# A modulated encoder layer on 8 cores: the first two projection pieces opened by chunks, the first one from rows not yet normalised

## The diff under test

The rows' four transfers are spread between the modulation tiles (ROWS_BEFORE). The first piece is multiplied by rows that are scaled but neither normalised nor shifted. The squares are made meanwhile; the token's root and the shift's product with the weights are applied to the first piece's result afterwards (first_shift, first_rows, scaled_values). Then each chunk is normalised, scaled and shifted into HS anew, and the second piece is also made chunk by chunk, in PG and PM. The stream brings later pieces earlier and modulation tiles 8 to 23 later. The queries' turn goes through PV after six of eight terms and not through PM after four; two of the states come a piece or a unit later; the last gate piece's low half may be made a piece earlier, and low halves may run three pieces ahead at OT0_AT; the first up product is taken to SBUF ahead of the low halves.

```diff
-ADA_PE = (0, 1, 2, 3, 4, 5, 7)
-STREAM = [("ada", 0), ("w", 0)] + [("ada", e) for e in range(1, 8)] + [("w", 1)] + [("ada", e) for e in range(8, 11)]
-STREAM += [("w", 2)] + [("ada", e) for e in range(11, 14)] + [("w", 3), ("ada", 14), ("ada", 15), ("w", 4), ("w", 5), ("ada", 16), ("w", 6)]
-STREAM += [("w", 7), ("ada", 17), ("ada", 18), ("w", 8), ("ada", 19), ("w", 9), ("ada", 20), ("w", 10), ("ada", 21), ("w", 11)]
-STREAM += [("ada", 22)] + [("w", n) for n in range(12, 17)] + [("ada", 23)] + [("w", n) for n in range(17, 20)]
+ADA_PE = (0, 1, 3, 5, 6, 7)
+STREAM = [("ada", 0), ("w", 0)] + [("ada", e) for e in range(1, 8)] + [("w", 1), ("w", 2), ("ada", 8), ("w", 3), ("ada", 9), ("w", 4)]
+STREAM += [("w", 5), ("ada", 10), ("w", 6), ("w", 7), ("ada", 11), ("ada", 12), ("w", 8), ("ada", 13), ("ada", 14), ("w", 9)]
+STREAM += [("ada", 15), ("ada", 16), ("w", 10), ("ada", 17), ("w", 11), ("ada", 18), ("w", 12), ("ada", 19), ("w", 13), ("w", 14)]
+STREAM += [("w", 15), ("ada", 20), ("w", 16), ("ada", 21), ("w", 17), ("ada", 22), ("ada", 23), ("w", 18), ("w", 19)]
+ROWS_BEFORE = {("ada", 0): 0, ("ada", 2): 1, ("ada", 4): 2, ("ada", 5): 3}
 STREAM += [("w", n) for n in range(20, NP)]
...
-    _at, _k = _free.pop(0)
+    _at, _k = _free.pop(next(n for n, f in enumerate(_free) if _e[0] == "w" or f[1] not in SPREAD))
...
-LOW_AT = [P_OUT[0] if n in P_UP[1:3] else min(a + 1, n) for n, a in enumerate(SPLIT_AT)]
+LOW_AT = [P_OUT[0] if n in P_UP[1:3] else a if n == P_GATE[-1] else min(a + 1, n) for n, a in enumerate(SPLIT_AT)]
...
-ST_AT = [(P_F[1], 2), (P_F[2], 2), (P_F[3], 2), (P_GK0, 0), (P_GV0, 7), (P_GV1, 7)]
+ST_AT = [(P_F[1], 2), (P_F[2], 2), (P_F[3], 2), (P_GK0, 0), (P_GK1, 0), (P_HQ[0], 0)]
...
-    return 3 if p in P_PR[:-1] else 0 if p == P_PR[-1] else 2 if p == P_NQ[0] or p >= NA_AT + NA_STEPS - 2 else 0
+    return 3 if p in P_PR[:-1] or p == OT0_AT else 0 if p == P_PR[-1] else 2 if p == P_NQ[0] or p >= NA_AT + NA_STEPS - 2 else 0
...
+        SQ_OF = ((0, 1), (2, 3), (1, 3), (2, 3))
...
+        SECOND = [[PG[:, 0:HALF], PG[:, HALF:T], PM[:, 0:HALF], PM[:, HALF:T]][u // 2][:, u % 2 * 256:u % 2 * 256 + 256] for u in range(8)]
...
+                if e in ROWS_BEFORE:
+                    j = ROWS_BEFORE[e]
+                    sp.dma_start(XT[:, 2 * j:2 * j + 2, :], xt[:, 2 * j:2 * j + 2, :]).then_inc(x_ld[j], 16)
...
+                        split_product(to[:, 0:w], terms[0:6], ends=False)
                         pe.wait_ge(nqtok_ready, 2)
-                        turn("nq", [NQTOK[:, n * P:(n + 1) * P] for n in range(4)])
-                        last = split_product(to[:, 0:w], terms[4:], begins=False)
+                        for n in range(4):
+                            last = pe.transpose(PV[:, n * P:(n + 1) * P], NQTOK[:, n * P:(n + 1) * P], IDENT)
+                        last.then_inc(pm_done, 1)
+                        last = split_product(to[:, 0:w], terms[6:], begins=False)
                     else:
...
-                if part_of == "lo_w":
+                    pe.wait_ge(h_hi, p * KD + k + 1)
+                    if p == 0:
+                        pe.wait_ge(first_hi, 1)
+                    if p or k >= 4:
+                        pe.wait_ge(hi_done, p + 1)
+                if part_of == "lo_w" and p == 0:
                     pe.wait_ge(first_lo, k // 4 + 1)
+                if part_of == "lo_w" and p:
+                    weights(p)
                 if part_of == "lo_h":
-                    pe.wait_ge(h_lo, k + 1)
+                    pe.wait_ge(h_lo, p * KD + k + 1)
                 for u in range(8):
-                    pos, to = PIECES[0]["units"][u][1], FIRST[u]
+                    if p and k == 0 and part_of == "hi" and u == 4:
+                        pe.wait_ge(row_read, 3)
+                        for h in range(2):
+                            pe.matmul(PM[:, h * HALF:(h + 1) * HALF], ONES, ZERO[:, :], start=True, stop=False)
+                    pos = PIECES[p]["units"][u][1]
                     c = slice(pos * P, pos * P + P)
                     end = part_of == "lo_h" and k == KD - 1
-                    last = pe.matmul(to, HS[:, KD + k if part_of == "lo_h" else k, c], w, start=False, stop=(end and u % 2 == 1))
+                    last = pe.matmul(to[u], HS[:, KD + k if part_of == "lo_h" else k, c], w, start=False, stop=(end and u % 2 == 1))
                     if end:
                         last.then_inc(unit_done, 1)
+                if p == 0 and part_of == "lo_h":
+                    pe.sem_inc(first_used, 1)
...
+            def square_sums():
+                for h in range(2):
+                    pe.wait_ge(sq_pair, 7 + h)
+                    pe.matmul(PG[:, h * HALF:(h + 1) * HALF], ONES, SQ[0][:, h * HALF:(h + 1) * HALF], start=True, stop=True
+                              ).then_inc(sq_used, 1)
+            def first_shift():
+                pe.wait_ge(row_in, 1)
+                pe.wait_ge(sum_read, len(ADA_PE))
+                for m in range(2):
+                    for k in range(KD):
+                        g, c = slice(NLR * (k % 4), NLR * (k % 4) + NLR), (k * 256, k * 256 + 256)
+                        w = part(LO, slot_of(0), *c) if m else high_cols(0, *c)
+                        last = pe.matmul(PM[g, HALF + 256:T], SHR0[:, k, :], w.bitcast(F32), start=(m == 0 and k < 4),
+                                         stop=(m == 1 and k >= 4))
+                last.then_inc(row_sum, 1)
+            def first_rows():
+                pe.wait_ge(rstd1, 2)
+                for n in range(8):
+                    pe.matmul(PM[:, 8 + n:9 + n], RSTD[:, n * P:(n + 1) * P], IDENT[:, 0:1], start=True, stop=True)
+                pe.wait_ge(row_read, 1)
+                pe.matmul(PM[:, HALF:HALF + 256], PICKS0[:, :], SHROWS0[:, :], start=True, stop=True).then_inc(row_sum, 1)
...
-            for j in range(4):
-                for h in range(2):
-                    if j == 3 or h == 0:
-                        pe.wait_ge(sq_pair, j + 1 + (h if j == 3 else 0))
-                    last = pe.matmul(PG[:, h * HALF:(h + 1) * HALF], ONES, SQ[2 * j][:, h * HALF:(h + 1) * HALF], start=(j == 0),
-                                     stop=(j == 3))
-                    if j == 3:
-                        last.then_inc(sq_used, 1)
             modulation_sums(0)
             modulation_columns(0)
-            for _ in range(3):
-                pe.matmul(BANK[0][:, 0:256], ONES, ZERO[:, 0:256], start=False, stop=False)
-            modulation_sums(1)
             for k in range(KD):
-                first_products(k, "hi")
-                if k + 1 in ADA_PE:
+                chunk_products(0, k, "hi")
+                if k == 0:
+                    modulation_sums(1)
+                if k in (2, 5, 6):
                     modulation_columns(k + 1)
-                first_products(k, "lo_w")
-                if k + 2 in ADA_PE:
-                    modulation_sums(k + 2)
-                first_products(k, "lo_h")
+                chunk_products(0, k, "lo_w")
+                if k == 0:
+                    modulation_columns(1)
+                if k == KD - 1:
+                    first_shift()
+                chunk_products(0, k, "lo_h")
+                if k == 1:
+                    modulation_sums(3)
+                if k == 4:
+                    modulation_sums(5)
+                    modulation_columns(5)
+                    square_sums()
+                    modulation_sums(6)
+                if k == 5:
+                    modulation_sums(7)
             pe.wait_ge(mod_read, len(ADA_PE))
+            first_rows()
+            for h in range(2):
+                pe.matmul(PG[:, h * HALF:(h + 1) * HALF], ONES, ZERO[:, :], start=True, stop=False)
+            for k in range(KD):
+                chunk_products(1, k, "hi")
+                chunk_products(1, k, "lo_w")
+                chunk_products(1, k, "lo_h")
...
-            for k in range(KD - 1):
-                if k % 2 == 0:
-                    act.wait_ge(x_ld[k // 2], 16)
-                F(SQ[k][:, :], XT[:, k, :], ACT.Square).then_inc(sq_ready, 1)
-            for h in range(2):
-                c = slice(h * HALF, (h + 1) * HALF)
-                act.wait_ge(sq_used, h + 1)
-                step(F(RSTD[:, c], PG[:, c], ACT.Ln, bias=EP[:, 0:1], scale=1.0 / D))
-            act.sem_inc(pg_free, 1)
-            for h in range(2):
-                c = slice(h * HALF, (h + 1) * HALF)
-                F(RSTD[:, c], RSTD[:, c], ACT.Exp, scale=-0.5).then_inc(rstd1, 1)
+            def squares(j):
+                act.wait_ge(x_ld[j], 16)
+                if j >= 2:
+                    act.wait_ge(sq_pair, 2 * j - 2)
+                for k in range(2):
+                    F(SQ[SQ_OF[j][k]][:, :], XT[:, 2 * j + k, :], ACT.Square).then_inc(sq_ready, 1)
+            def token_roots():
+                for h in range(2):
+                    c = slice(h * HALF, (h + 1) * HALF)
```

(249 more changed lines are left out.)

12 lines of the change are left out of this document (3 added, 9 removed).

## What the kernel has to compute

```python
mod = silu(c) @ w_ada + b_ada                       # w_ada 1024 x 6144, one vector for all tokens
shift1, scale1, gate1, shift2, scale2, gate2 = split(mod, 6)
h = rmsnorm(x, norm1_w) * (1.0 + scale1) + shift1   # x: 1024 tokens x 1024
p = h @ w_in                                        # all three mixers' inputs and gates
o_na, o_gla, o_hg = neighborhood_attention(...), gla_branch(...), hgrn2_branch(...)
merged = g_na * (o_na @ w_proj_na) + g_gla * (o_gla @ w_proj_gla) + g_hg * (o_hg @ w_proj_hgrn)
x = x + gate1 * (merged @ w_out)
h = rmsnorm(x, norm2_w) * (1.0 + scale2) + shift2
x = x + gate2 * ((silu(h @ w_ffn_gate) * (h @ w_ffn_up)) @ w_ffn_down)
return rmsnorm(x, final_norm_w)
```

## The kernel as it stood

| stretch, us | TensorE busy | VectorE busy | ScalarE busy | DMA, GB/s |
|---|---|---|---|---|
| 0 to 10 | 5.22 | 2.06 | 5.22 | 187 |
| 10 to 20 | 7.33 | 5.45 | 6.10 | 323 |
| 20 to 30 | 8.02 | 6.03 | 5.67 | 350 |
| 30 to 40 | 10.00 | 8.45 | 7.46 | 345 |
| 40 to 50 | 10.00 | 7.68 | 5.57 | 289 |
| 50 to 60 | 9.54 | 8.52 | 9.11 | 182 |
| 62 to 88 | 25.54 | 19.57 | 12.28 | 225 |
| 88 to 100 | 12.00 | 6.71 | 4.80 | 264 |
| 100 to 115 | 15.00 | 13.99 | 4.47 | 70 |
| 115 to 130 | 15.00 | 13.99 | 6.54 | 150 |
| 350 to 450 | 96.35 | 72.79 | 71.33 | 290 |
| 450 to 561 | 102.84 | 93.95 | 81.96 | 281 |
| whole span 560.9 | 534.2 | 405.2 | 328.3 | 209 |

### One profiled run, no edit

One profiled execution on the slowest core, in us unless ns is written; L12 is line 12 of the kernel. 1 busy time (PEld: TensorE's weight loads), 2 busy tenths in 40 slices (PEclk: granted clock), 3 DMA queues, 4 the chain that ended last, 5 costly groups with the idle time before them and its releaser, 6 DMA issues.

```text
span 560.9 us, 9599 instructions; the slowest of 8 cores (556.1 to 560.9 us)
## 1 busy us (share of the span) xinstructions
PE 534.2 (95%) x3820; PEld 474.4 (85%) x3820; DVE 405.2 (72%) x632; ACT 328.3 (59%) x431; POOL 30.1 (5%) x32
## 2 busy tenths in 40 slices
PE   6699999999999999989999999999999999999995
PEld 4278898888858998988999899788988778999995
DVE  3587965999784663786565944766879478999894
ACT  5576733342225832754736336777995268888861
POOL 0000000000000000001556300000000000000000
PEclk9999999999999999999999999999999999999999
DMA  8996777241241506408822228996887999999931
GB/s 220 345 344 209 240 230 280 91 160 37 76 152 51 211 1 201 175 1 229 301 76 76 76 76 233 338 312 222 286 289 241 335 355 351 345 341 344 343 137 37
DMA packets 28323, 117.37 MB, mean 209 GB/s; under 512 B 2152, under 2 KB 14328, under 8 KB 16120
## 3 DMA queue, kind: packets, MB, share of 16 engines
q1 hardware_dynamic: 28280, 116.77, 61.9%
HBM read 116.23 MB, written 0.53 MB: 208 GB/s over the span
## 4 chain that ended last, share of the span: by engine, by line
PE 61%; DVE 12%; ACT 12%; DMA 10%; issue 4%; SPq 1%; ACTq 0%; DVEq 0%
PE BANK L621 42%; DMA RAW<-in_stream 10%; PE PG L640 4%; ACT HI L1019 3%; DVE LO L567 3%; PE PM L785 2%; PE PG L798 2%; PE PG L842 2%; DVE XB L1579 2%; PE PG L815 1%; PE BANK L695 1%; ACT XT L1055 1%; ACT HS L1052 1%; DVE HS L1424 1%; DVE PX L1491 1%
## 5 line engine op out<-in xcount | busy, mean ns | idle before, releaser
L567 DVE TENSOR_TENSOR LO<-RAW,HI 128x2048 fp32r<-128x2048 f32 (+1 forms) x73 | 162.2, 2231 | 29.6 <-ACT HI L1019 28.1
L621 PE MATMUL BANK<-HI,HS 128*128 128x256 f32 x880 | 162.2, 286 | 1.8 <-DVE LO L567 1.4
L1019 ACT ACTIVATE HI<-RAW 128x2048 fp32r<-128x2048 f32 x72 | 136.0, 1893 | 29.5 <-DMA RAW<-in_stream 20.3
L621 PEld LDWEIGHTS BANK<-HI,HS 128*128 128x128 f32 x880 | 136.7, 191 | 4.8 <-issue 2.4
L621 PE MATMUL BANK<-LO,HS 128*128 128x256 f32 x440 | 124.4, 283 | 0.0
L621 PE MATMUL BANK<-HS,HI 128*128 128x512 f32 (+1 forms) x384 | 110.7, 366 | 1.2 <-DVE LO L567 1.2
L621 PEld LDWEIGHTS BANK<-LO,HS 128*128 128x128 f32 x440 | 84.1, 191 | 0.0
L621 PEld LDWEIGHTS BANK<-HS,HI 128*128 128x128 f32 x384 | 69.7, 188 | 11.8 <-DVE LO L567 1.4
L621 PE MATMUL BANK<-HS,LO 128*128 128x512 f32 (+1 forms) x192 | 69.6, 362 | 0.0
L1375 DVE CUSTOM_DVE_ANT_0 RAW<-RAW,CB 128x1024 f32<-128x1024 f32 x34 | 41.6, 1225 | 16.8 <-DMA RAW<-in_stream 15.7
L621 PE MATMUL BANK<-HI,H2H 128*128 128x256 f32 x168 | 48.5, 289 | 0.7 <-DVE H2L L1707 0.7
(11 more groups left out here) (304 smaller groups left out, 808.1 us busy)
## 6 DMA issues: line engine op xcount, KB each, us to landing
RAW<-in_stream SPq DMA_DIRECT2D x100, 1024.0 KB, 12.1
XT<-in_xt SPq DMA_DIRECT2D x4, 1024.0 KB, 12.2
BIAS<-in_bias SPq DMA_DIRECT2D x8, 320.0 KB, 8.3
RAW<-in_stream SPq DMA_DIRECT2D x2, 512.0 KB, 5.6
G<-gate_rows SPq DMA_DIRECT2D x2, 512.0 KB, 6.0
CSTG<-in_cst SPq DMA_DIRECT2D x1, 640.0 KB, 5.6
XO<-in_xo SPq DMA_DIRECT2D x1, 512.0 KB, 11.9
NF<-in_nfin SPq DMA_DIRECT2D x1, 512.0 KB, 11.9
```

Source lines behind the costliest of these rows:

```text
L567: ins = engine.tensor_tensor(part(LO, k, *c), part(RAW, k, *c), high_cols(p, *c).bitcast(F32), ALU.subtract)
L621: last = pe.matmul(to, l, r, start=(begins and k == 0 and m == 0), stop=(ends and k == n - 1 and m == 2))
L1019: F(high_cols(p, 0, width), part(RAW, k, 0, width), ACT.Copy).then_inc(hi_done, 1)
```

## Forecast, written ahead of the run

TensorE was taken to set the pace, after an opening spent waiting for supply. 3 us from the opening and 2 us from later waits gave 562.55 - 5 = 557.5 us, range 554 to 562.

## Timing with the edit

New time over old: 1.063, so slower.

The changed kernel takes 598.41 us (median of 4 runs, 597.07 to 618.62) against 562.42 us; ratio 1.063, 95% interval 1.060 to 1.066. Measured once more beside the experiments it took 591.44 us against 563.87 us, ratio 1.048, 1.046 to 1.050. Runs in which some cores ran at a lower clock than the others are left out of the ratios but not of the medians, which would be at most 0.8 us lower without them, but for one where the single runs are given.

What follows compares the result with a forecast made beforehand.

Steps and rivals of the forecast that it cites:

- a side risk: 100 to 115 us, VectorE 93% busy: half of six moved tiles' 17 us becomes TensorE waiting, 566 us; slower 0.11.
- The early start: Opening: products begin after one MB of rows instead of four, at about 17 us instead of 29.5.
- the pace after it: First piece: modulation tile 7 still near 47 us, last two chunks end near 57 instead of 62.7, 6 us at most.
- The additions: Opening's path: added work less one sum and its columns (1.4 us), together some 3 us, so the opening gains 3.
- Shift products: Opening: 16 products added on the path, 1.07 us, as a modulation sum of the same shape.
- rows and columns: Opening: eight one-column products and a row product added on the path, about 1 us.
- four fills: Opening: four fills of 512 columns added on the path, about 0.5 us each, 2 us.
- The late orders: After the opening: reach perhaps half of waits for low halves (2.6), queries' tokens (1.0), two states (about 1): 2 us.

Runs made afterwards that it cites:

- The late reorderings alone: Kernel before with only the queries' turn through PV, two states later, low halves earlier and the first up product ahead of them: 561.20 us against 564.32.
- the late tiles alone: Kernel before, own opening, with the changed stream order and places of modulation tiles from the second piece on: 588.46 us against 563.87.

## Review

### Why the prediction was wrong

The forecast was 557.5 us, 5 us faster, with slower at 11%. Measured: 598.4 us against 562.4, and 591.4 against 563.9 when taken again, 27.6 us slower. The main cause is the new order of the modulation tiles in the stream and on VectorE, which was meant only to make room for the new opening. Put alone into the kernel before, it took 588.5 us against 563.9: 24.6 of the 27.6 us. The late reorderings alone gave 3.1 us (561.2 against 564.3, on another chip). If the parts add up, which no run shows, 27.6 - 24.6 + 3.1 = 6.1 us of loss are left for the new opening.

- **The moved tiles were priced as VectorE's work only, and as a side risk.** The prediction put nothing for them into its sum. It feared them where VectorE is 93% busy, from 100 to 115 us, and gave that 566 us and a small chance. Right suspect, wrong mechanism, place and size. A modulation tile also holds one of four stream slots: the next transfer in that slot is issued only when VectorE has summed the tile, and the queue issues what stands behind it later still. With tiles 8 to 13 gone from the second piece, twelve instead of nine tiles are summed from 100 to 290 us. In the changed kernel the chain there runs tile sum, 7.8 us of transfer, tile sum, 5.1 us, and later 6.6, 4.8 and 8.2 us of transfer in turn, with VectorE idle meanwhile. TensorE stops where such a transfer is the last thing ahead of the gate keys or of a low half: 20.2 us from 190 to 300 us with the tiles alone, 3.6 in the kernel before, and at 0.50 after these stops some 7.7 us more are lost (an estimate from the windows). With tile 8 taken into an idle time of VectorE the changed kernel took 584.6 and 586.0 us in the two runs in which no core's mean clock was under 0.97, and with tile 19 behind the gate keys as well 580.2 us: 1.029 times the kernel before, instead of 1.048. That the ring of slots is what costs is read from the chains; no run changed the ring alone. The evidence was in the trace of the kernel before: from 100 to 290 us its DMA queue waited 119.6 us, in 9 waits, for VectorE's tile sums, and VectorE 10.4 us for transfers. The prediction never asked who frees the slots. These waits (total us, times, longest) in the kernel before, and then with the tiles' new order alone:

```profile
SPq L556 <- DVE MOD L1376: 119.6, 9, 20.0
DVE RAW L1375 <- DMA RAW<-in_stream: 10.4, 2, 6.2
```

```profile
SPq L556 <- DVE MOD L1376: 140.4, 12, 24.1
DVE RAW L1375 <- DMA RAW<-in_stream: 16.3, 3, 7.4
```

- **The early start was right, the pace after it was not.** Products were to begin at 17 us and began at 17.7. The chunks were to end near 57 us and ended at 62.4. The last two chunks were put behind the last tile alone. In fact TensorE stood before the second, third and fifth chunk (1.7, 0.7 and 2.5 us for scaled rows, 0.8 for a tile). At the third and the fifth that is because tiles 2 and 4 are two VectorE passes of 1.22 us each, in a row with squares and low halves. The fifth chunk started at 40.1 us for that reason. From 41 us its products ran at a clock of 0.50 (1.48 us for six that take 0.88 elsewhere), and the sums of squares, 1.96 us, for which the prediction had no term on this path, lay ahead of the sixth.
- **The additions were too cheap.** Shift products, priced at 1.07 us as one sum, are two sets and took 1.9 us (59.5 to 61.35); rows and columns 2.2 us for 1; four fills 2.6 us for 2 (0.65 each; the prediction's 0.5 was also misread, as 3.89 us over six is 0.65). Altogether 6.7 - 1.4 = 5.3 us instead of 3. Instead of gaining 3 us the opening loses 4.65 by the start of the third piece (91.09 against 86.44).
- **A term was missing: the first piece's values leave late.** The values are the first piece's result, copied out by ScalarE. ScalarE is busy with the second piece's rows and a high half until 86 us and then waits for the scaled values, which VectorE makes from 88.3 us, so both pieces' 22 copies stand in a block from 88.8 to 100.7 us, ahead of the third piece's. VectorE idled 9.1 us for a high half behind them, and TensorE stood 3.5 us before the first turn of KB (the decayed keys of the first forget-gate head). With tile 8 summed in that idle time this stop was gone; in the kernel with late tiles and the old opening it never appeared.
- **The late orders were right in direction and somewhat undersized.** 2 us were promised from the waits for low halves (2.6 us), for the queries' tokens (1.0) and for two states; alone the late reorderings gave 3.1. The token and state waits are gone on the three cores compared, those for low halves fell on one core and rose on two, so which order gave how much stays open.
- **The clock was left out.** The profile of the kernel before stays at 1.00 as long as TensorE works, so the sum held no term for it. In the changed kernel the stops of 2.5 us and more are followed by a few us at 0.50: a stop of 3.8 us put into the kernel before cost some 5.6 us. The first profile also had 0.81 from 130 to 292 us, which looked like the cause of everything; the kernel taken again, with a profile without it, was only 7 us faster.

### What to carry to other kernels

Before a load is moved later in a ring of buffers, list for each slot who frees it and what is queued behind it: the price of a consumer moved late is a chain of release, transfer and consumption, not its busy time. Look at the waits of the DMA queue itself in the stretch that receives the load; where it already waits for the engine that gets more to free (119.6 us here) and that engine in turn waits for transfers (10.4 us), there is little room for more. And measure a supporting rearrangement alone: here it cost 24.6 us, in service of an opening that was forecast to give 3.

### What the runs showed of the hardware

The granted clock has a third value. 0.81 was held on all eight cores from about 130 to 292 us in one profile of the changed kernel; in one profile of the changed kernel with modulation tile 8 summed early only cores 2, 3, 6 and 7 had it, from about 30 to 188 us. Both times it was broken by some us at 0.50. Core 7 and then core 0 in that profile:

```profile
74.00:186.00 112.00, 112.00 (x563) 98.67 (x563) 80.75 (x176) 51.33 (x68) 0.00 (x0) 0.81 0.23 65
```

```profile
74.00:186.00 112.00, 111.13 (x642) 92.13 (x641) 90.11 (x200) 55.89 (x75) 0.00 (x0) 1.00 0.22 76
```

Both times it lasted about 160 us and ended while matmuls went on, and both times it began some 3 to 10 us after cores had come back from 0.50; in the second profile the four others had come back at the same time and stayed at 1.00. The Trainium skill (page TensorE: Matmul & The Clock Gate, Part 1) tells of a peak-current limiter that takes a whole die to 13/16, which is 0.81, and holds it while the load lasts. The value agrees; the extent doesn't: two cores of each die had it and two had not, and it ended under load. (In a run of that kernel without a profile, of 603.62 us, cores 0 and 1 had a mean clock of 0.93 and the six others 0.98.) What sets it off stays open: the same kernel had it in one profile and not in another, and a stop of 3.8 us with its 0.50 afterwards, put into the kernel before, was followed by 1.00 in the profile. A core with a mean clock under 0.95 was found in none of 26 runs of the kernel before, of the late orders alone and of the kernel with tiles 8 and 19 moved, but in 6 of 10 runs of the changed kernel, 2 of 4 with tile 8 early, 2 of 6 with the late tiles alone and 1 of 4 of the kernel before with a stop. That long stops have a part in it is a guess that fits these counts and that no run tests.

A slower TensorE can hide a slow supply. At 0.81 the slowest core of the changed kernel waited 7.7 us for bank releases, at 1.00 16.6 us, so what a clock costs can't be read as the share by which its matmuls are longer.
